# Moving the pair-sum loads and stores from GpSimd's DMA queue to SyncE's in a decoder layer

### What is the reference?

```python
u = rms_norm(h, mlp_pre_g)
a = square(relu(u @ w_up))          # 512x1024 @ 1024x4096
h = h + rms_norm(a @ w_down, mlp_post_g)   # 512x4096 @ 4096x1024
```

### Which lines change?

The four helpers that load a pair, store the sums and alternate between both move from GpSimd's program to SyncE's, and with them all 15 loads and 15 stores. They stand between the up loads there. The loop over the up loads now starts at 2, with the loads of step 1 written out around the first two pair loads. The last two stores come after down chunk 1 and before the load of the last gain.

```diff
             for j in range(2):
                 chunk(UP_CH + j, w_up_v[:, :, 256 * j:256 * j + 256], CW)
+            def load_pair(j, n):
+                sp.dma_start(stage[j][:, :].rearrange("p (k n) -> p k n", k=2),
+                             w_down_v[:, bass.ds(n * 2, 2), :]).then_inc(stage_in[j], 16)
+
+            def store_sums(j, n):
+                sp.dma_start(sums[bass.ds(n, 1)].rearrange("o p n -> p (o n)"), stage[j][:, :]).then_inc(stage_out[j], 16)
...
+            def next_sums(i, j):
+
+                sp.wait_ge(stage_sums, i * 8 + (4 * j - 12))
+                store_sums(j, i * 2 + (j - 4))
+                sp.wait_ge(stage_out[j], i * 16 - 16)
+                load_pair(j, i * 2 + (j - 2))
+
+            up_load(1, 0)
+            sp.wait_ge(sq, 6 * NT)
+            sp.wait_ge(h_ready, 2 * NT)
+            load_pair(0, 0)
+            up_load(1, 1)
+            load_pair(1, 1)
+            with sp.Fori(2, NF // 4) as i:
                 for j in range(2):
                     up_load(i, j)
+                    next_sums(i, j)
...
             down_chunk(0)
+            next_sums(NF // 4, 0)
             down_chunk(2)
             down_chunk(1)
+            for j in (1, 0):
+                sp.wait_ge(stage_sums, 4 * (NF // 2 - 1 - j))
+                store_sums(j, NF // 2 - 2 - j)
             sp.wait_ge(y_s, 2 * NT)
             sp.dma_start(post_g[:, :], mlp_post_g.to_broadcast([P, D])).then_inc(g_post_in, 16)
             for c in range(3, NDOWN):
...
-            pool.wait_ge(h_ready, 2 * NT)
-            for j in range(2):
-                load_pair(j, j)
-            with pool.Fori(2, NF // 4) as i:
-                for j in range(2):
-                    next_sums(i, j)
-            next_sums(NF // 4, 0)
-            for j in (1, 0):
-                pool.wait_ge(stage_sums, 4 * (NF // 2 - 1 - j))
-                store_sums(j, NF // 2 - 2 - j)
```

More of the change, by code:

```diff
@@ L346, in up_load @@
                              w_up_v[:, :, bass.ds(i * 512 + j * 256, 256)]).then_inc(raw_in[j], 16)
-            with sp.Fori(1, NF // 4) as i:
+            def next_sums(i, j):
[10 more added lines that the diff above has]
+            with sp.Fori(2, NF // 4) as i:
                 for j in range(2):
                     up_load(i, j)
+                    next_sums(i, j)
             def down_chunk(c):
```

### What did one profiled run look like?

One profiled execution on the slowest core, in us unless ns is written; L12 is line 12 of the kernel. 1 busy time (PEld: TensorE's weight loads), 2 busy tenths in 40 slices (PEclk: granted clock), 3 DMA queues, 4 the chain that ended last, 5 costly groups with the idle time before them and its releaser, 6 DMA issues.

```text
span 589.1 us, 8370 instructions
## 1 busy us (share of the span) xinstructions
PE 573.3 (97%) x2900; PEld 482.9 (82%) x2900; DVE 412.2 (70%) x787; ACT 309.9 (53%) x651; POOL 124.7 (21%) x195
## 2 busy tenths in 40 slices
PE   7999999989999999999999999999999999999994
PEld 7988898878787788898888888888888888888883
DVE  3549573688888614636775775778678889877897
ACT  5573162678899615445335335336244666565561
POOL 1163110245789500230111111110000001000004
PEclk9999999999999999999999999999999999999999
DMA  8451422000220055205878778688977564555503
GB/s 290 145 145 54 155 95 72 1 1 2 72 73 1 2 187 193 86 19 192 286 267 320 271 281 323 252 293 321 341 268 248 201 215 152 211 209 185 175 0 142
DMA packets 43489, 99.36 MB, mean 169 GB/s; under 512 B 3904, under 2 KB 22080, under 8 KB 39616
## 3 DMA queue, kind: packets, MB, share of 16 engines
q1 hardware_dynamic: 36176, 67.48, 34.1%
q0 software_dynamic: 6240, 31.46, 13.4%
q10 hardware_dynamic: 1040, 0.00, 0.1%
HBM read 81.11 MB, written 17.83 MB: 168 GB/s over the span
## 4 chain that ended last, share of the span: by engine, by line
PE 91%; DVE 4%; ACT 2%; issue 1%; DMA 1%; SPq 0%; POOL 0%; DVEq 0%; POOLq 0%; ACTq 0%
PE bank L1210 29%; PE bank L1211 29%; PE bank L1212 29%; PE bank L1380 2%; DVE pT_lo L804 1%; ACT probs L624 1%; DVE bank L936 1%; DMA x_sb<-in_x 1%; PE bank L1216 1%; PE bank L1249 1%; PE bank L1317 0%; DVE kT_lo L804 0%; ACT uT_hi L512 0%; PE bank L1333 0%; ACT pT_hi L512 0%
## 5 line engine op out<-in xcount | busy, mean ns | idle before, releaser
L1210 PE MATMUL bank<-uT_hi,w_hi 128*128 128x512 f32 (+1 forms) x280 | 104.1, 372 | 0.0
L1211 PE MATMUL bank<-uT_lo,w_hi 128*128 128x512 f32 (+1 forms) x280 | 103.8, 371 | 0.0
L1212 PE MATMUL bank<-uT_hi,w_lo 128*128 128x512 f32 (+1 forms) x280 | 103.8, 371 | 0.0
L512 ACT ACTIVATE w_hi<-w_raw 128x1024 fp32r<-128x1024 f32 (+2 forms) x65 | 62.6, 1008 | 71.1 <-PE bank L1212 71.1
L804 DVE TENSOR_TENSOR w_lo<-w_raw,w_hi 128x1024 fp32r<-128x1024 f32 (+1 forms) x57 | 67.8, 1231 | 29.5 <-ACT w_hi L512 29.4
L1210 PE MATMUL bank<-w_hi,a_hi 128*128 128x512 f32 x224 | 87.2, 389 | 0.0
L1211 PE MATMUL bank<-w_lo,a_hi 128*128 128x512 f32 x224 | 87.1, 389 | 0.0
L1212 PE MATMUL bank<-w_hi,a_lo 128*128 128x512 f32 x224 | 87.1, 389 | 0.0
L807 DVE SCALAR_TENSOR_TENSOR w_lo<-w_raw,g_up,w_hi 128x256 fp32r<-128x256 f32 x128 | 52.1, 479 | 49.0 <-ACT w_hi L512 49.0
L512 ACT ACTIVATE w_hi<-w_raw,g_up 128x256 fp32r<-128x256 f32 x128 | 53.0, 496 | 46.1 <-PE bank L1212 33.9
L1210 PE MATMUL bank<-w_hi,uT_hi 128*128 128x512 f32 (+1 forms) x160 | 61.9, 387 | 0.0
(11 more groups left out here) (151 smaller groups left out, 1021.3 us busy)
## 6 DMA issues: line engine op xcount, KB each, us to landing
w_raw<-in_w_up SPq DMA_DIRECT2D x16, 1024.0 KB, 5.3
stage<-in_w_down POOLq DMA_DIRECT2D x15, 1024.0 KB, 7.6
pair_sums<-stage POOLq DMA_DIRECT2D x15, 1024.0 KB, 6.4
w_raw<-pair_sums SPq DMA_DIRECT2D x15, 1024.0 KB, 4.8
w_raw<-in_w_down SPq DMA_DIRECT2D x13, 1024.0 KB, 5.8
w_raw<-in_w_in SPq DMA_DIRECT2D x6, 1024.0 KB, 5.9
w_raw<-in_w_out SPq DMA_DIRECT2D x4, 1024.0 KB, 4.8
x_sb<-in_x SPq DMA_DIRECT2D x8, 256.0 KB, 6.1
```

What stands on the lines that cost most here:

```text
L512: return nc.scalar.activation(out, whole, ACT.Copy, scale=scale)
L1210: nc.tensor.matmul(out, lh, rh, start=start, stop=False)
L1211: nc.tensor.matmul(out, lh, rl, start=False, stop=False)
L1212: return nc.tensor.matmul(out, ll, rh, start=False, stop=stop)
```

### How fast was the old version?

| what | before |
|---|---|
| median of three runs | 590.72 us (590.71 to 590.77) |
| profiled execution | 590.71 us, span 589.1 us |
| PE busy | 573.3 us (97%) |
| DVE busy | 412.2 us (70%) |
| ACT busy | 309.9 us (53%) |
| POOL busy | 124.7 us (21%) |
| chain that ended last, PE's share | 91% |
| q1 (hardware queues) | 67.48 MB, 34.1% of 16 engines |
| q0 (GpSimd's software queue) | 31.46 MB, 13.4% of 16 engines |
| last gain load, post_g<-in_mlp_post_g | 10.1 us to landing |
| down weights, w_raw<-in_w_down | 5.8 us to landing |
| longest wait of GpSimd for a store of pair sums | 9.5 us |

### What happened to the run time?

The edit cost 0.82% of the run time.

| what | before | after |
|---|---|---|
| median | 590.72 us (590.53 to 590.77, 4 runs) | 595.95 us (593.0 to 596.85, 4 runs) |
| ratio to before | | 1.0082 (95% interval 1.0051 to 1.0111) |
| profiled execution | 590.71 us, span 589.1 us | 595.35 us, span 593.5 us |

The kernel became 0.8% slower. It also became uneven: before, four runs lay within 0.24 us of each other, after within 3.85 us. All 21 executions of the changed kernel on record took between 591.83 and 597.96 us. Of 25 more runs of the kernel before, 24 took 590.25 to 590.94 us and one 593.21 us.

What follows compares the result with a forecast made beforehand. The prediction took TensorE to bound the kernel where the change acts. The path gains 0 us and loses 0 us, so 590.7 us stays, with 589.9 to 591.6 us as the range.

Steps and rivals of the forecast that it cites:

- TensorE bounds the up projection: From 290 to 330 us TensorE is busy for all 40.00 us at the full clock, DMA for 0.79 of it.
- no operand would reach it late there: Up projection: only a transfer so late that TensorE stops, or a slower TensorE, can move the end.
- GpSimd's issuing of the transfers was off the path: GpSimd loses about 0.65 us of issuing for each of 30 transfers, off the path; the path gains 0 us.
- the fit of the waits: Up loop: store takes 6.4 us, SyncE is free at about 304.6, next buffer at 305.3; up load leaves on time.
- a store of 9.5 us: Up loop: the next up load would leave some 2.5 us late, with some 11 us to spare.
- The strongest way to slower: Seam to down projection: gain load and down chunk 3 after last store, 22.3 us against 16, giving 597 us.
- The range: Whole kernel: 589.9 to 591.6 us; chances faster by over 0.2% 0.08, within 0.2% 0.80, slower by over 0.2% 0.12.

### Why was the prediction wrong?

The main cause: in the changed kernel SyncE's program is a closed lap of pair load, up load, store and the landing of that store, and with three transfers of 1 MB issued within 1.6 us of each other it comes to take 11.69 us, against a half step of TensorE of 10.89 us. SyncE then falls some 0.8 us further behind in every half step, so that at the seam to the down projection weight chunk 1 is issued at 423.7 us in place of 414.7. An estimated 5.7 of these 9 us are drift and the rest is the landing of one store that chunk 1 stands behind there, which TensorE could have borne alone. TensorE stops there for 3.0 us, and the next nine matmuls run at the lower clock level (1.2 GHz) and take 3.75 us in place of 2.04, which costs 1.7 us. With only the order of up load and store exchanged in that loop, the kernel took 590.49 us, as before the change (590.47 us on the same chip). The forecast had been 590.7 us, no change, with a range to 591.6; the measured time was 595.95 us.

- That TensorE bounds the up projection, and that no operand would reach it late there, was right: it was busy for 40.00 of 40.00 us between 290 and 330 us in the changed kernel too, and didn't stop before 434 us. ScalarE did wait twice for an up load late in the projection, for 4.7 us together, which TensorE didn't feel.
- That GpSimd's issuing of the transfers was off the path, so that its removal gains nothing, was right. With just the stores or just the pair loads moved, the kernel took 590.47 and 590.65 us, and with all of them moved and the order exchanged 590.49 us, none of them faster than before.
- The step that failed was the fit of the waits: the store lands in 6.4 us, so SyncE is free again at about 304.6 us, and the next raw buffer comes free only at 305.3. The 6.4 us was the median of a store in another arrangement, in GpSimd's queue, with the pair load 2 to 4 us ahead of it there and the up loads on SyncE. Behind two loads on SyncE's queue it took 9.8 us by the median. The sum had 0.7 us of slack in it and a term that was 3.4 us too small.
- The step behind it failed too, and it matters more: a store of 9.5 us was weighed (the up load leaves 2.5 us late, some 11 us are to spare) as if each half step began afresh. By its own terms it was 9 us to spare, 17 - 2.5 - 5.3, but that isn't what failed. SyncE's program is in order, and here its lateness was carried on. The next pair load and up load left late, so they stood closer ahead of the next store, and it landed later. In the trace SyncE reached the pair load 7.1, 7.5, 8.5, 9.3 and 10.4 us after the stores issued at 287.26, 298.13, 309.03, 319.90 and 330.79. It never caught up.
- The strongest way to slower was placed at the right seam, and its 597 us is near the 595.95 measured, but by luck, as it was reckoned from the wrong transfers. It named the gain load and down chunk 3 behind the last store. TensorE had one wait there in the trace, for the low part of chunk 1, and none for chunk 3. The way to slower was priced at one point, without what the laps ahead of it leave behind.
- The range had no term for the clock. Of the 21 executions of the changed kernel, the four with a mean granted clock of 0.996 to 0.998, as the kernel before has it, took 591.83 to 593.86 us; the five with 0.990 took 596.85 to 597.96 us. So in the first four 1.1 to 3.1 us were lost with no visible loss of clock, and the rest goes with the clock. Why it differs from run to run stays open.
- It wasn't a slower kind of queue: with only the stores on SyncE's hardware queue they landed in 8.3 us and the time stayed at 590.47 us.
- It wasn't merely the order at the seam: with down chunk 1 put ahead of the wait for the store there, and the drift left in, the kernel took 594.85 us. In the trace of its slowest run VectorE then waited 6.0 us for a late pair load and TensorE 3.8 us for VectorE.

The runs don't tell how far a shorter lap would have to be below 10.88 us, nor how much of the 10.2 us landing is moving data and how much is confirming the end of it.

The Trainium skill, page "DMA: Bandwidth & Descriptors", section "Queues, rings and completion order", says that each DMA engine takes descriptors of one queue in order and goes round between queues packet by packet. The traces agree: on one queue a store landed in 4.9 us (median) when it was issued 0.6 us ahead of the up load, and in 9.8 us behind it. With the stores alone in GpSimd's separate queue they took 9.2 us, and the up loads beside them 10.8 us in place of 8.1.

### What carries over to other kernels?

When DMAs that wait for another DMA to land go into an engine's in-order program, add up one lap of it (every issue and every landing that the next issue depends on) and compare it with the period of the loop; slack of each transfer against its consumer only says how many laps it takes until the drift shows. Take the landing times from an arrangement with the same neighbours, and issue the transfer whose landing is waited for ahead of the ones that nobody waits for soon. Look for the damage not only in the loop but where the drift shows, at the next phase's first loads.

### What did the runs show of the hardware?

- The landing time of one 1 MB store of the same tile had medians of 4.9, 6.4, 8.3, 9.2 and 9.8 us in five kernels. The kind of queue alone doesn't decide it: on SyncE's queue it was 4.9 with no load directly ahead and 9.8 with two, and on GpSimd's 6.4 and 9.2. What share the queue itself has isn't shown: 6.4 on GpSimd's and 8.3 on SyncE's were measured with the pair load 2 to 4 us ahead in the one kernel and about 2 us in the other.
- A stop of TensorE of 3.0 us was followed by nine matmuls in 3.75 us, most of them 0.43 us apart in place of 0.227 us: the second part of the cost, 1.7 us, is more than half of the first. In the trace with down chunk 1 moved ahead a stop of 3.8 us was followed by 14 matmuls in 6.08 us, which cost 2.9 us more.
- The changed kernel's four runs spread over 3.85 us, and those of the kernel with down chunk 1 moved ahead over 2.89 us, where ten runs of the kernel with the order in the loop exchanged spread over 0.55 us: the two kernels that drift are also the uneven ones. Single slower runs occur without a drift as well, as one of 25 of the kernel before, at 593.21 us.
